# First attention: VectorE's row maximum over token keys first, context keys second, in even query slots

## What was changed

In even slots `row_max` takes the token keys first and the context keys second; odd slots keep context first. So that it can begin before the context scores are made, TensorE counts the scores twice a slot on `ml_s`, after the token scores and after the context scores. An even slot's first instruction waits for the token scores alone, its second for the context scores. `context_read(t)` is the count of `ml_x` at which the context scores of slot `t` have been read (2t+1 in odd slots, 2t+2 in even ones), which TensorE awaits before it writes bank 4 again.

```diff
+        def context_read(t):
+
+            return 2 * t + (1 if t % 2 else 2)
...
-                    sp.wait_ge(S("ml_s"), 8 * (h + 1))
+                    sp.wait_ge(S("ml_s"), 16 * (h + 1))
...
                         if c0 == T and t:
-                            pe.wait_ge(S("ml_x"), 2 * (t - 1) + 1)
+                            pe.wait_ge(S("ml_x"), context_read(t - 1))
...
-                    last.then_inc(S("ml_s"), 1)
+                        if c0:
+                            last.then_inc(S("ml_s"), 1)
...
-                    pe.wait_ge(S("ml_x"), 2 * min(2 * u + 3, SLOTS - 1) + 1)
+                    pe.wait_ge(S("ml_x"), context_read(min(2 * u + 3, SLOTS - 1)))
...
-                    dve.wait_ge(S("ml_s"), t + 1)
+                    parts = ((0, T, 2 * (t % 2)), (T, KEYS, 4))
+                    dve.wait_ge(S("ml_s"), 2 * t + 1 + t % 2)
...
-                    for n, (c0, c1, o) in enumerate(((T, KEYS, 4), (0, T, 2 * (t % 2)))):
+                    for n, (c0, c1, o) in enumerate(reversed(parts) if t % 2 else parts):
                         if n:
+                            dve.wait_ge(S("ml_s"), 2 * t + 2)
                             dve.wait_ge(S("ml_x"), 2 * t + 1)
-                        nc.vector.tensor_tensor_reduce(..., keyB[h % 2][1 - n], ...
+                        nc.vector.tensor_tensor_reduce(..., keyB[h % 2][1 if c0 else 0], ...
```

More of the change, by code:

```diff
@@ L2478, in row_max @@
                     top = mx[:, 16 + qt:17 + qt]
-                    for n, (c0, c1, o) in enumerate(((T, KEYS, 4), (0, T, 2 * (t % 2)))):
+                    for n, (c0, c1, o) in enumerate(reversed(parts) if t % 2 else parts):
                         if n:
+                            dve.wait_ge(S("ml_s"), 2 * t + 2)
                             dve.wait_ge(S("ml_x"), 2 * t + 1)
-                        nc.vector.tensor_tensor_reduce(tmp[t % 2][:, c0:c1], ps[:, o * HALF:o * HALF + c1 - c0], keyB[h % 2][1 - n], qrate[:, qt, h:h + 1],
+                        nc.vector.tensor_tensor_reduce(tmp[t % 2][:, c0:c1], ps[:, o * HALF:o * HALF + c1 - c0], keyB[h % 2][1 if c0 else 0], qrate[:, qt, h:h + 1],
                                                        top if n else -3e38, ALU.mult, ALU.max, top).then_inc(S("ml_x"), 1)
```

## What the kernel has to compute

```python
# q: 8 heads x 1024 x 96; k_all: 1280 keys (1024 tokens, then 256 context); v_all: 1280 x 64 a head
def latent_attention(q, k_all, v_all):
    scale = HEAD_QK ** -0.5
    def one_block(qblk):                      # 128 queries
        s = jnp.einsum('bqhd,bkhd->bhqk', qblk, k_all) * scale
        p = jax.nn.softmax(s, axis=-1)
        return jnp.einsum('bhqk,bkhd->bqhd', p, v_all)
    ...
```

## Where the time went without the edit

| | |
|---|---|
| measured time | 3129.71 us |
| profiled execution | 3128.82 us, span 3127.0 us, granted clock 0.986 |
| whole span, busy | PE 95%, DVE 48%, ACT 29%, POOL 33% |
| first attention, 455 to 751 us, busy of 296.00 us | PE 269.35, DVE 246.97, ACT 190.75, POOL 8.55; granted clock 1.00 |
| waits of 460 to 745 us: ACT `Ea` (`flip_hi`) for PE `flips` | 80.8 us, 58 times |
| PEld `flips` for ACT `tmp` (`exps`) | 24.9 us, 31 times |
| DVE `row_max` for PE L426 (`scores`) | 24.8 us, 30 times |
| PE `flips` for DVE `Ea` (`flip_lo`) | 17.9 us, 22 times |
| ACT `tmp` (`exps`) for DVE `mx` (L2485) | 13.2 us, 32 times |
| `row_max` instructions, median | context 0.48 us, token 1.34 us |

### Profiler output for the unedited kernel

How to read it: one execution, slowest core, us unless ns; L and a number is a source line. 1 busy time by engine, 2 the same in 40 slices (tenths; PEclk the granted TensorE clock), 3 DMA queues, 4 the chain that set the end, 5 groups by cost and what they waited for, 6 DMA issues and landing times.

```text
span 3127.0 us, 37139 instructions
## 1 busy us (share of the span) xinstructions
PE 2965.6 (95%) x14854; PEld 2453.0 (78%) x14854; DVE 1510.9 (48%) x2276; ACT 921.5 (29%) x1604; POOL 1041.4 (33%) x458
## 2 busy tenths in 40 slices
PE   7999989899999999999999999998999999999996
PEld 3886778888787888888888877786887787777785
DVE  5943138887525313131334353546246566654545
ACT  5122236664113101010111112303145455543302
POOL 1333240001585434344444442342321222112242
PEclk9999999999999999999999999998999999999998
DMA  5534573221532111111111111111331211111112
GB/s 237 201 120 163 182 233 85 72 71 62 181 115 101 48 50 52 48 47 47 47 53 47 61 54 54 34 48 29 108 121 55 57 52 55 55 48 48 34 48 88
DMA packets 118665, 258.94 MB, mean 83 GB/s; under 512 B 47292, under 2 KB 69340, under 8 KB 114288
## 3 DMA queue, kind: packets, MB, share of 16 engines
q1 hardware_dynamic: 118512, 256.81, 25.2%
HBM read 212.30 MB, written 45.97 MB: 83 GB/s over the span
## 4 chain that ended last, share of the span: by engine, by line
PE 73%; DVE 15%; ACT 5%; issue 3%; DMA 2%; POOL 1%; SPq 1%; ACTq 0%; DVEq 0%; POOLq 0%
PE ps L424 21%; PE ps L426 21%; PE ps L425 21%; ACT tmp L1758 3%; DVE tmp L2482 2%; PE ps L1655 2%; PE ps L1266 2%; DVE acc L2286 2%; DVE Ea L2259 2%; DVE tmp L2927 2%; PE ps L1641 1%; PE ps L1254 1%; DMA raw<-in_w 1%; DVE Z L2262 1%; DVE mx L2711 1%
## 5 line engine op out<-in xcount | busy, mean ns | idle before, releaser
L831 POOL TENSOR_TENSOR whi<-raw,onesf 128x1024 fp32r<-128x1024 f32 x191 | 370.4, 1939 | 1942.8 <-PE ps L426 1869.6
L424 PE MATMUL ps<-Hb_hi,whi 128*128 128x512 f32 x1424 | 573.9, 403 | 11.6 <-DVE Y L2684 5.9
L426 PE MATMUL ps<-Hb_hi,wlo 128*128 128x512 f32 x1424 | 556.7, 391 | 0.0
L425 PE MATMUL ps<-Hb_lo,whi 128*128 128x512 f32 x1424 | 556.1, 391 | 0.0
L833 POOL TENSOR_TENSOR wlo<-raw,whi 128x1024 fp32r<-128x1024 f32 x191 | 513.9, 2690 | 14.9
L424 PEld LDWEIGHTS ps<-Hb_hi,whi 128*128 128x128 f32 x1424 | 268.8, 189 | 62.6 <-issue 8.1
L426 PEld LDWEIGHTS ps<-Hb_hi,wlo 128*128 128x128 f32 x1424 | 267.9, 188 | 57.9
L425 PEld LDWEIGHTS ps<-Hb_lo,whi 128*128 128x128 f32 x1424 | 268.8, 189 | 48.2
L1758 ACT ACTIVATE tmp<-tmp,mx 128x1280 f32<-128x1280 f32 (+2 forms) x192 | 187.1, 975 | 105.9 <-DVE mx L2927 90.6
L1758 ACT ACTIVATE tmp<-ps 64x256 f32<-64x256 f32 (+2 forms) x97 | 57.8, 596 | 540.5 <-PE ps L426 467.3
L424 PE MATMUL ps<-Uhi,whi 128*128 128x512 f32 x512 | 199.2, 389 | 0.0
(11 more groups left out here) (455 smaller groups left out, 5817.5 us busy)
## 6 DMA issues: line engine op xcount, KB each, us to landing
raw<-in_w SPq DMA_DIRECT2D x201, 512.0 KB, 3.5
adas<-in_ada SPq DMA_DIRECT2D x16, 1024.0 KB, 4.8
raw<-in_w SPq DMA_DIRECT2D x44, 256.0 KB, 3.8
adaE<-in_ada SPq DMA_DIRECT2D x4, 2048.0 KB, 22.9
gate_d<-gst SPq DMA_DIRECT2D x16, 512.0 KB, 2.7
v_d<-VS SPq DMA_DIRECT2D x2, 4096.0 KB, 14.2
ncB<-cum_d SPq DMA_DIRECT2D x16, 512.0 KB, 3.6
Vx<-v_d SPq DMA_DIRECT2D x16, 512.0 KB, 4.3
```

The source lines that it names most:

```text
L424: nc.tensor.matmul(o, wh, xh, start=start, stop=False)
L425: nc.tensor.matmul(o, wh, xl, start=False, stop=False)
L426: return nc.tensor.matmul(o, wl, xh, start=False, stop=stop)
L831: nc.gpsimd.tensor_tensor(whi[b][:, 0:w], raw[b][:, 0:w], onesf[:, 0:1].to_broadcast([P, w]), ALU.mult).then_inc(S("split_hi"), 1)
```

## Expected

A loop through TensorE, VectorE and ScalarE was taken to pace the first attention, once per pair of slots. Saving 0.35 us in each of 32 pairs gives 11.2 us, a little lost at the edges: 3119 us, between 3116 and 3124.

## Measured

The edit hardly moved the run time (-0.19%).

The changed kernel took 3124.85 us, the median of 20 runs (3120.64 to 3131.3), beside 3130.26 us (3127.8 to 3135.55) for the kernel before: ratio 0.9981, 95% interval 0.9974 to 0.9988. That is 5.4 us faster, where 11 us were forecast.

What follows compares the result with a forecast made beforehand.

Steps and rivals of the forecast that it cites:

- nothing is added but one signal and one satisfied wait a slot: Around VectorE's two maximum instructions in each slot: the change's only additions, given no cost in the forecast.
- TensorE then has 0.4 us of slack left before the turning, so it does not bind: In the first attention's loop: with the exponential 0.35 us earlier, TensorE would still be ready 0.4 us before turning it.
- VectorE's 0.35 us earlier start: Even slot's first maximum instruction: would start at 600.90 us, after the token scores, 0.35 us earlier in each of 32 pairs.
- ScalarE's bound: Exponential after the split of the slot before: could start 1.24 us after the split's start, 0.37 us earlier than now.
- The feared wait for the shared bank of the context scores: TensorE awaiting VectorE's later read before writing bank 4: if 0.55 us late, 0.2 us lost a pair, 3136 us; slower 0.03.

## Looking back

### Why the prediction was half right

The forecast was 3119 us, between 3116 and 3124; the kernel took 3124.85 us, against 3130.26 before. The direction and the mechanism held; the gain was 5.4 us, half of what was forecast, because three things were missed.

**The main cause of the gain** is that VectorE begins an even slot's maximum when the token scores are made, without waiting for the context scores, and that this lies on the loop TensorE, VectorE, ScalarE, TensorE that paces the first attention. Its idle time ahead of that instruction went from 0.91 to 0.55 us, and the ordinary pair of slots from 9.10 to 8.85 us. With the new order but the old wait for all scores the pair stayed at 9.10 us and the time did not move (ratio 1.0): the order by itself does nothing.

**The step that failed first: "nothing is added but one signal and one satisfied wait a slot".** It was put at zero, and it is the largest miss. So an ordinary pair gained 0.25 us instead of 0.35. With both conditions counted on one semaphore, so that one wait is enough, the instructions were 37139 again and the ordinary pair took 8.74 us, 0.36 us less, as against 0.35 in the forecast; 29 pairs took 263.01 us instead of the changed kernel's 266.24, so the wait cost 3.2 us there. Its five runs had a median of 3123.33 us, too few to tell it from the changed kernel by the time alone, but three of them can be held beside the kernel before at the same granted clock, and were 11.0 to 12.6 us faster, where the changed kernel is 6.7 to 8.6. With the added wait left out in odd slots alone, the ordinary pair stayed at 8.85 us: it costs where it lies on the loop. The wait alone in the kernel before made the pair 9.20 us and the kernel slower by a ratio of 1.0024.

The Trainium skill (VectorE: DVE Perf Modes, "The DRAIN you can't avoid") measured that a semaphore between VectorE instructions costs nothing extra. The traces do not contradict that for the single wait, whose gap stayed at 0.52 us, but they limit it: the second wait cost 0.11 us. The Trainium skill (Perfetto Trace Analysis, "Identifying Dependency Chains") says that an instruction with waits on several engines may get extra instructions ahead of it that hold the additional conditions; the count of 64 agrees.

**The step that failed second: TensorE's clock was left out.** In both traces of the changed kernel the granted clock fell from 2.4 to 1.2 GHz for most of 4 us at 550 us, right after TensorE had waited 1.39 us for VectorE, and 20 matmuls took 4.12 us instead of 2.63. The kernel before waits 1.39 us at the same place and kept 2.4 GHz there. That is 1.5 us: over 29 pairs the changed kernel won 272.08 - 266.24 = 5.84 us, and would have won about 7.35 without the fall, 0.25 a pair or 8 us for 32. The average granted clock of its runs was 0.9849 beside 0.9857; at equal clock it was 6.7 to 8.6 us faster, over all runs about 6. The 20 runs of the result had six at 0.983 or less, and show 5.4 us; in 11 later runs there was none, and the difference was 7.3 us.

**The step that failed third: "TensorE then has 0.4 us of slack left before the turning, so it does not bind", taken from one pair and applied to all.** Seven pairs have 8 more matmuls, which turn a head's inverse sums, and there TensorE's weight load had waited only 0.17 to 0.18 us for the exponential. After the change TensorE waits nowhere in these pairs, and they went from 9.10 to 8.94 us only, 0.15 us instead of 0.35; with the second wait taken away they stayed there (8.94 to 8.96). The seven pairs after them, in which TensorE waits until VectorE has multiplied a head's output by the inverse sums, gained 0.34 to 0.35 us (9.47 to 9.13, and 11.21 to 10.86 where the clock did not fall), so that the mean is 0.25 us all the same: that it equals an ordinary pair's gain is luck.

Why the clock falls there in one kernel and not in the other is not settled. The other kernels whose second wait or earlier start changed the length of the pairs had such a fall as well, each in the values matmuls after one of the three 1.39 us waits (at 549.15, 623.65 and 631.32 us), and one of them had another at the start of the stage; the kernel before and the one with the order alone had none in the stage in their single traces. Nor is it shown that runs at a low clock are chance: of the kernels with such a fall 10 of 51 runs were at 0.983 or below, of the two without it 0 of 45. The Trainium skill (TensorE: Matmul & The Clock Gate, "Part 1: The HAM clock gate") says that the clock follows how busy the engine has been of late; the falls come after waits, which agrees, but equal waits without a fall show that the wait alone does not decide.

**What held.** VectorE's 0.35 us earlier start was there to 0.01 us. ScalarE's bound was right too: its exponential can follow the start of the split by about 1.24 us, and the kernel with one wait reached 1.25. The chain of waits of the changed kernel named ScalarE at 1.36 us as the holder; taking 0.11 us from VectorE moved the exponential by as much, so VectorE held it. The feared wait for the shared bank of the context scores did not come: TensorE went on to the odd slot's context scores without a stop (the first context matmul started at 602.94 us, 0.23 us after the last token matmul).

### What to carry to other kernels

An early start that is bought with a second wait on the same instruction pays for that wait: take 0.1 us for each one on a loop off the sum, and see whether both conditions can be counted on one semaphore. Read the slack of each engine on the loop in every kind of pair, not in one: here TensorE had waited 0.18 us for the exponential in seven of 31 pairs, and 1.02 in the pair looked at. Where a chain of waits changes its holder after a change and two causes end within 0.03 us of each other, take a little from one of them and look whether the next instruction moves. For a difference of a few microseconds in a TensorE-bound kernel, list the granted clock beside each time and compare at equal clock too.

### What was not expected of the hardware

- A wait that is satisfied long before still cost VectorE 0.10 to 0.11 us as the second wait of an instruction; as the only wait it left the gap at 0.04 to 0.05 us (1.28 us instruction, next start after 1.33 us with one wait and 1.43 or 1.44 us with two).
- In a stage in which TensorE is over 90% busy, a 1.39 us wait was followed by 4 us at a granted clock of 0.56 to 0.59 at the same microsecond in two executions of one kernel, on different occasions, and by no fall in another kernel with the same wait.
- The second of two maximum instructions takes 0.06 us more than the same one in first place (0.54 beside 0.48 us for 256 keys, 1.34 beside 1.28 for 1024), whichever it is, so the order is neutral.
